# Dealing the sample tokens' expert rows over the slots of another stage, and requesting V rows ahead

### What does this kernel compute?

```python
merged = sigmoid(gate_s) * (ssm_out @ w_branch_ssm) + sigmoid(gate_a) * (attn_out @ w_branch_attn)
h = _layer_norm(ALPHA * x + merged @ w_out, ln1_g, ln1_b)
# _peer, in blocks of 128 tokens
q = (h @ w_q).reshape(128, 8, 2, 128)
s1, s2 = einsum('thd,kd->thk', q[:, :, 0], k1), einsum('thd,kd->thk', q[:, :, 1], k2)
v1, i1 = top_k(s1, 16); v2, i2 = top_k(s2, 16)
top, pos = top_k(all sums v1 + v2, 16)      # 256 candidates per head
eidx = (i1 * 128 + i2) at pos
gate = softmax(top)
act = gelu(einsum('td,thkd->thk', h, u_tab[eidx]))
f = einsum('thk,thkd->td', gate * act, v_tab[eidx])
y = _layer_norm(ALPHA * h + f, ln2_g, ln2_b)
```

### What does the change do?

`A_DOTS` and `A_ADDS` give the row steps of each slot. Slots 0 to 11 keep their numbers of steps (U and V counts change places in slots 5 to 11). Slots 12 to 15 go from 5, 5, 5, 5 steps to 4, 4, 3, 2, and the sixteen output slots from 28 steps in all to 27. Four U steps and 21 V steps are left for the time behind the start of the norm, where it was none and 17. The requests of the first four sample V rows move from slot 3 and 4 to slot 1. The last sample gelu moves behind the norm on ScalarE. The first four prompt V rows are requested ahead of U rows 16 to 23, and V requests then keep four rows further ahead of the U order than before.

```diff
-A_DOTS = [4, 4, 4, 3, 3] + [3, 2] * 5 + [3] + [1] * 12 + [0] * 4
-A_ADDS = [0, 0, 0, 2, 2] + [2, 3] * 5 + [2] + [1] * 16
+A_DOTS = [4, 4, 4, 3, 3] + [2, 3] * 3 + [2] + [2, 2, 1, 1] + [1] * 13 + [0] * 3
+A_ADDS = [0, 0, 0, 2, 2] + [3, 2] * 3 + [3] + [2, 2, 2, 1] + [1] * 14 + [0] * 2
...
+V_EARLY = 1
...
 # ScalarE
-                for h in range(PAIRED):
+                for h in range(PAIRED - 1):
                     if HEAD_DOTTED[h] + 1 == i:
                         sample_gelu(h)
...
+            sample_gelu(PAIRED - 1)
 
             with act.Fori(0, KT // RING) as i:
...
 # GpSimd
             for i in range(SLOTS_B):
                 for e in range(U_FROM[i], U_TO[i]):
                     sample_u(e)
-                for e in range(V_FROM[i], V_TO[i]):
+                if i == V_EARLY:
+                    for e in range(VA):
+                        sample_v(e)
+                for e in range(max(VA, V_FROM[i]), V_TO[i]):
                     sample_v(e)
...
             late = EA - LATE
+            for e in range(U_TO[-1], EA):
+                sample_u(e)
             for e in range(V_TO[-1], late + VA):
                 sample_v(e)
...
-            for n in range(URING + EA - late - VA, AHEAD):
+            for n in range(URING + EA - late - VA, PTOP):
                 u_row(n)
             pool.wait_ge(va_used, EA)
+            for n in range(VA):
+                v_row(n)
+            for n in range(PTOP, AHEAD):
+                u_row(n)
             pool.wait_ge(used, N_ALL)
             pool.wait_ge(ht_done, 4 * PT)
             for n in range(ROWS):
                 if n + AHEAD < ROWS:
                     u_row(n + AHEAD)
-                v_row(n)
+                if n + VA < ROWS:
+                    v_row(n + VA)
...
 # VectorE, behind the norm
+            for e in range(U_TO[-1], EA):
+                sample_dot(e)
             for e in range(V_TO[-1], EA - LATE):
                 sample_add(e)
             dve.wait_ge(sx_ready, 4)
             tile_topk(0)
```

More of the change, by code:

```diff
@@ L121 @@
 U_FROM, V_FROM = [A_PRE] + U_TO[:-1], [0] + V_TO[:-1]
-assert U_TO[-1] == EA and V_TO[-1] <= EA
+assert U_TO[-1] == EA - URING and V_TO[-1] <= EA - PTOP
+V_EARLY = 1
 LATE = 9
-HEAD_DOTTED = [next(i for i in range(SLOTS_B) if U_TO[i] >= (h + 1) * PTOP) for h in range(PAIRED)]
+HEAD_DOTTED = [next(i for i in range(SLOTS_B) if U_TO[i] >= (h + 1) * PTOP) for h in range(PAIRED - 1)]
 assert all(V_TO[i] <= PTOP * sum(d < i for d in HEAD_DOTTED) for i in range(SLOTS_B))
```

### What did one profiled run look like?

How to read it: one execution, slowest core, us unless ns; L and a number is a source line. 1 busy time by engine, 2 the same in 40 slices (tenths; PEclk the granted TensorE clock), 3 DMA queues, 4 the chain that set the end, 5 groups by cost and what they waited for, 6 DMA issues and landing times.

```text
span 2675.1 us, 24049 instructions
## 1 busy us (share of the span) xinstructions
PE 2223.6 (83%) x9018; PEld 1304.8 (49%) x9018; DVE 1522.6 (57%) x2405; ACT 199.0 (7%) x376; POOL 883.0 (33%) x828
## 2 busy tenths in 40 slices
PE   8999999987779999798996778777767777677778
PEld 6666667642228888687882223233223332233223
DVE  7799830100027666766677665566665766655654
ACT  0111120210000100001111000000000000000000
POOL 0111111110001443431536445454434454445441
PEclk9999999999889999899998999999999999999999
DMA  5233377889998999997899999999999999999997
GB/s 209 97 123 119 112 271 271 314 319 419 376 369 356 405 422 422 421 421 328 329 368 401 422 422 421 422 414 421 415 422 413 414 418 418 419 422 415 415 421 298
DMA packets 138516, 955.27 MB, mean 357 GB/s; under 512 B 16448, under 2 KB 19264, under 8 KB 29888
## 3 DMA queue, kind: packets, MB, share of 16 engines
q0 software_dynamic: 101376, 725.66, 65.9%
q1 hardware_dynamic: 37056, 228.53, 21.7%
HBM read 946.23 MB, written 6.85 MB: 356 GB/s over the span
## 4 chain that ended last, share of the span: by engine, by line
DMA 41%; PE 27%; DVE 17%; POOL 7%; issue 7%; ACT 1%; SPq 0%; DVEq 0%; POOLq 0%; ACTq 0%
DMA arena<-in_peer_u,arena 30%; PE ps L573 7%; PE ps L550 6%; POOL arena L1402 6%; DVE arena L1812 5%; DMA arena<-in_peer_v,arena 5%; DMA arena<-in_w 5%; PE ps L635 4%; PE ps L1010 3%; PE ps L784 2%; PE ps L717 1%; DVE arena L1741 1%; POOL arena L1375 1%; DVE arena L1683 1%; DMA arena<-in_cache 1%
## 5 line engine op out<-in xcount | busy, mean ns | idle before, releaser
L1010 PE MATMUL ps<-arena 128*128 128x512 f32 x1984 | 929.2, 620 | 318.3 <-DVE arena L1826 308.8
L1812 DVE CUSTOM_DVE_ANT_0 arena<-arena 128x2048 f32<-128x2048 f32 x256 | 586.4, 2291 | 455.6 <-DMA arena<-in_peer_u,arena 455.4
L1010 PEld LDWEIGHTS ps<-arena 128*128 128x128 f32 x1984 | 379.2, 198 | 867.4 <-issue 867.1
L550 PE MATMUL ps<-arena 128*128 128x256 f32 (+1 forms) x2560 | 572.9, 385 | 21.4 <-DVE arena L1782 19.3
L550 PEld LDWEIGHTS ps<-arena 128*128 128x128 f32 x2560 | 487.9, 192 | 98.7 <-DVE arena L1782 21.3
L1402 POOL DMA_INDIRECT arena<-in_peer_u,arena x256 | 324.5, 1268 | 608.2 <-DVE arena L1812 561.6
L1402 POOL DMA_INDIRECT arena<-in_peer_v,arena x256 | 296.3, 1158 | 107.4 <-issue 71.6
L573 PE MATMUL ps<-arena 128*128 128x320 f32 x768 | 216.3, 437 | 0.0
L1375 POOL DMA_INDIRECT arena<-in_peer_u,arena x64 | 88.1, 1377 | 359.8 <-DVE arena L1710 193.9
L1755 DVE SCALAR_TENSOR_TENSOR arena<-arena 128x2048 f32<-128x2048 f32 x63 | 148.3, 2354 | 79.6 <-DMA arena<-in_peer_v,arena 75.3
L1741 DVE CUSTOM_DVE_ANT_0 arena<-arena 128x2048 f32<-128x2048 f32 x64 | 146.2, 2294 | 64.6 <-DMA arena<-in_peer_u,arena 64.2
(11 more groups left out here) (256 smaller groups left out, 1392.3 us busy)
## 6 DMA issues: line engine op xcount, KB each, us to landing
arena<-in_w SPq DMA_DIRECT2D x188, 1024.0 KB, 8.1
arena<-in_cache POOLq DMA_DIRECT2D x48, 768.0 KB, 8.2
arena<-in_cache POOLq DMA_DIRECT2D x16, 1024.0 KB, 7.8
arena<-in_w SPq DMA_DIRECT2D x16, 768.0 KB, 8.5
arena<-in_peer_u,arena POOLq DMA_INDIRECT x320, 17.3
arena<-in_peer_v,arena POOLq DMA_INDIRECT x320, 18.5
out_kv<-arena SPq DMA_DIRECT2D x4, 960.0 KB, 11.5
arena<-in_xT SPq DMA_DIRECT2D x4, 640.0 KB, 7.8
```

Source lines behind the costliest of these rows:

```text
L550: ins = pe.matmul(out, lhs(k), rhs(k), start=(k == 0), stop=(k == n - 1))
L1010: ins = pe.matmul(ps[:, b0 + q, :], diag[:, e % DIAGS, :], vb[v][:, q * 512:(q + 1) * 512], start=False, stop=True, skip_group_check=True)
L1812: dve.tensor_tensor_reduce(ub[k], ub[k], htok[n // EXPERTS], 1.0, 0.0, ALU.mult, ALU.add, act_[:, place:place + 1]).then_inc(u_used, 1)
```

### What were the times without the change?

| what | value |
|---|---|
| time, median of 3 runs (lowest to highest) | 2672.87 us (2669.93 to 2674.02) |
| span of the profiled execution | 2675.1 us |
| TensorE busy | 2223.6 us (83%) |
| VectorE busy | 1522.6 us (57%) |
| GpSimd busy | 883.0 us (33%) |
| moved by DMA | 955.27 MB, mean 357 GB/s |
| chain of waits, shares of the span | DMA 41%, TensorE 27%, VectorE 17%, GpSimd 7%, issue 7% |
| largest entry of that chain | DMA into the row buffers from `peer_u`, 30% |

### What happened to the run time?

Change in run time: +1.0%.

The changed kernel takes 2700.87 us (median of 4 runs, 2700.39 to 2703.12) beside 2673.44 us for the kernel before on the same chip: a ratio of 1.010, 95% interval 1.0087 to 1.0112. It is 27 us slower, where 2654 us had been predicted.

What follows compares the result with a forecast made beforehand. It took TensorE (in the merge), then transfers (from the norm's start), to bound the kernel. Stall gone, added V rows and idle time filled summed to 16 - 10 + 13 = 19 us gained: 2654 us, with 2641 to 2666 holding 8 times in 10.

Steps and rivals of the forecast that it cites:

- the added sample rows and the four prompt V rows ahead can fill some 12 to 13 us: Query stage: of about 9 us and 7 us idle in two windows, these rows fill some 12 to 13 us.
- After that the transfers are saturated to the end: Behind the query stage's two windows with idle time: transfers stay saturated until the kernel ends.
- the sum for the sample rows: Merge to query stage: 16 us of stall gone, less 10 us for four more V rows, plus 13 us idle filled.
- the stall at the end of the merge: Last merged tile waits on VectorE: about 16 us of the stall goes, and the norm begins that much earlier.
- The early requests: Sample V requests in slot 1 fill idle transfer time early in the merge, 6 us in one window, supplying the norm.
- the strongest way to the other side: Sixteen row steps ahead of the first top-k, 37 us instead of 19, delay its indices; all gain lost, 2680 us.
- the norm's idle 19 us stay: In the norm: the transfers' idle 19 us are not changed by the new distribution of row steps.

### Why was the prediction wrong?

In the stage that decides, GpSimd requests "rows" of `peer_u` and `peer_v`, 1.05 MB each, into two rings of buffers, four for U and eight for V. VectorE frees a U buffer by its dot product. A V buffer comes free when VectorE has made a diagonal of weights and TensorE has summed the row with it. "The deal" is the new distribution of the sample tokens' row steps over the slots.

The main cause of the loss is the order of the prompt's V requests. With that order alone put into the kernel before, it took 2697.7 us beside 2675.6; with it alone put back in the changed kernel, 2674.3 us. The prediction took the four V rows ahead for a filler of idle transfer time. Two of its steps failed there. One is "the added sample rows and the four prompt V rows ahead can fill some 12 to 13 us", a term of the sum: the idle time of the transfers between 800 and 1450 us was 55.0 us before and 54.7 us in the changed kernel. The other is "After that the transfers are saturated to the end": from 1450 us to the end they stood idle for about 30 us before and 56 us in the changed kernel, and those 26 us are the loss. Three things came together.

- **A ring's slack became a wait.** At the place in the order where U row n + 24 is requested, the kernel before goes on with V row n. Its buffer was used by row n - 8, long done. The changed kernel goes on with V row n + 4, which needs the buffer of row n - 4. VectorE makes the diagonal of that row only then, and TensorE takes 3.7 us for it. GpSimd issues requests in order, so that the U request behind stood as well. Behind each top-k, when VectorE has made no dots for some 10 us, the second U request followed the first after 8.1 to 9.2 us instead of 5.65, and the transfers ran low: the time from the first diagonal to the last dot rose from 1167.7 to 1180.4 us. The Trainium skill says that the queues of ScalarE, VectorE and GpSimd are "strict FIFO" (PSUM — Partial Sum Buffer, Engine vs sequencer instructions), and that a wait on a semaphore happens at the issuing sequencer, not at the DMA engines (DMA: Bandwidth & Descriptors, Anatomy of one DMA); the 8.6 us between two U requests behind a top-k, 5.7 before, agree. With a lead of two rows the 5.65 us were back, and this stretch took 1165.2 us. With half of TensorE's matmuls left out, they were back too, with a lead of four, and both orders took the same time (2669.6 and 2670.3 us). The sum of the waits is not the price: GpSimd stood 371 us before TensorE between 1450 and 2600 us in the changed kernel and 6 us in the kernel before, but it still stood 281 us in the kernel with the halved work, which lost nothing.
- **They came too late for the gap, and ahead of what was waited for.** The prediction put them into the idle time of the transfers at 1375 to 1400 us. But in GpSimd's order they stand behind U rows 13 to 15, which wait for dots that come after the second top-k; there they held up U rows 16 to 23. VectorE waited up to 10 us for these, and the first diagonal came at 1438.3 instead of 1426.4 us. With the V rows put in front of U row 13 the gap was filled, from 298 to 402 GB/s, and the kernel was still 4 us slower, as a gap of the same size came at 1425 us.
- **Nothing gives it back at the end.** The last 24 V rows come after the last dot in any order, and TensorE takes 2.58 us for each, a little more than the 2.49 us of a transfer. So TensorE sets the pace there in either order, and the rows that arrived ahead save nothing. From the last dot to the end it took 81.0 us before and 82.6 after. Only with TensorE's work halved did the rows ahead shorten the end, from 77.9 to 69.1 us.

Another step that failed is the sum for the sample rows, 16 us for the stall at the end of the merge less 10 us for four more V rows, with part of the idle time filled. That the stall would go was right: the output product started 10 us earlier, and without the early sample V requests it started 17.5 us earlier (1111.96 instead of 1129.46), close to the forecast 16. The early requests, called a help in the prediction, held up the U rows of the first slots, and TensorE stopped for 7.5 us at 900 us; with them taken out the median went from 2674.3 to 2668.8 us, with intervals that still overlap a little. The norm began 13 us earlier in the changed kernel, but the first prompt dot came at 1321.5 instead of 1320.4 us: the sixteen row steps ahead of the first top-k lasted to 1303.6 us. The prediction named this as the strongest way to the other side, at 2680 us. By then the 13 us were indeed gone. But these steps are not what the time hangs on: with four of them moved behind the top-k the first dot came 13 us earlier, and nothing was saved (2670.2 beside 2668.8 us). With the new deal alone the time was 2674.3 us beside 2675.6, no change and not 7 us more.

The limit, as long as the old request order keeps the transfers full afterwards, is their idle time up to that point: 55.0 us between 800 and 1450 us before, 54.6 with the new deal alone. The prediction held that the norm's idle 19 us stay and that the gaps behind it fill up. In truth a gap of 8 us opened ahead of the norm, where the last slots have no row step left that would free a buffer, and the gap at the second top-k grew from 7 to 11 us. In part that is because the query product's weights, of which 0.79 MB were still transferred there in the kernel before, were through earlier; the rest of it was not traced.

What of the 27 us is not settled to the microsecond is how the loss at the start (12 us by the first diagonal) and that of the end belong together. The first diagonal's delay is no idle time of the transfers, but a change of order: four V rows, 10 us, went ahead of U rows. At the end, where those four rows are missing from the queue, TensorE's rate keeps the 10 us from coming back. That reading fits the idle time behind 2600 us, about 20 us before and 30 after, and the kernels with halved work, but no run separates it from the rest.

The best version found has the new deal without either of the two changes to the V requests' order, and two of the remaining row steps in VectorE's wait within the norm: 2666.1 us, ratio 0.9970 (0.9960 to 0.9979), with 46.3 us of idle transfer time by 1450 us. The new deal without the two order changes alone took 2668.8 us, and the two do not differ clear of their intervals.

### What carries over to other kernels?

- Where one engine issues the requests of two rings in a fixed order, a request further ahead in one ring is a wait in the other: compute for every request which use of its buffer it waits for, and how many steps of the consumer lie between. Here a lead of four in a ring of eight turned that wait on, and a lead of two did not.
- A large sum of waits isn't a loss by itself. Look at what the wait delays at the moments when the transfers have run low: here the distance of two U requests behind a top-k told the kernels that lost time in the long stretch from those that did not, and the sum of GpSimd's waits did not.
- When a stage is limited by transfers, sum up the transfers' idle time up to the point from which they are full, and check that they stay full behind it. Work that was moved from one side of a gap to the other left that sum as it was here, though a stage in between began 13 us earlier.
- Filling a gap in the transfers with rows that the next engine doesn't wait for can push the wanted ones back: here the gap was filled and the kernel was 4 us slower.

### What did the runs show of the hardware?

Two readings stand out. With all rings supplied, the transfers held 420 to 423 GB/s over many windows of 50 us, and 420 GB/s over 550 us in the kernel before. A row landed 15.7 to 18.5 us after its request in the median over both kernels; at one row of 1.05 MB in 2.49 us that is, by estimate, about seven rows under way at a time. Between 1375 and 1450 us, where the transfers had run low, the medians were 8.7 to 11.0 us. So a large part of the time from a request to its landing is what stands ahead of it. And a request for an indirect transfer of 128 rows of a table kept GpSimd for 0.93 us at the least and up to 3.0 us, mean 1.27 us for prompt U and 1.16 us for prompt V rows before. After the change it was 1.22 and 1.42 us. What makes some of them long was not tried.
